# First attention of a hybrid decoder: value products once per group of four head pairs, 512 columns moving

## The chip, the core and the metric

The kernel runs on one core of a Trainium2 chip. The metric is the device time of one execution in microseconds; the value to compare is the median of three runs. TensorE (PE) multiplies and transposes, VectorE (DVE), ScalarE (ACT) and GpSimd (POOL) work on elements, SyncE (SP) issues DMAs. Each has an instruction stream of its own, carried out in order; they meet at semaphores.

## The reference

The kernel computes a whole decoder trunk of two layers on 2048 tokens and 16 learned meta tokens, width 1024: a sliding-window attention, a mixture of experts, a latent attention, a second mixture of experts, a final norm. The change lies in the first attention alone:

```python
qkv = h @ w_qkv + b_qkv              # 16 query heads, 2 key/value heads, head width 64
q, k = apply_rope(q), apply_rope(k)
# each block of 128 tokens sees: 16 meta tokens, the block before, its own block
s = jnp.where(mask, q @ k.T, NEG_INF)
m = jnp.maximum(jnp.max(s), sink)
p = jnp.exp(s - m) / (jnp.sum(jnp.exp(s - m)) + jnp.exp(sink - m))
o = p @ v
```

So a head has 16 + 256 = 272 scores for a token. Everything is f32.

## The kernel before, in words

The stages of the trunk run one after another; the first attention (`attention_a`, from L153) is the first of them, and the next one begins with its own loads when the last output of attention has been written. All is unrolled.

Tokens are cut into 17 tiles of 128 (n = 0 to 16, the first holds the meta tokens). A tile has eight steps k = 0 to 7, one for each pair of heads (one head of either key/value group, g = 0, 1), so there are 136 steps q = 8n + k. Four steps make a quad H, i = 0 to 3 within it; a tile has two quads. The work of one step passes down the engines and appears in TensorE's order at three places:

- step q: scores of the pair (L651, three products for each g, from q and k split in a high and a low part) into a PSUM bank S[q % 2]. VectorE masks, scales and takes the row maximum (L554, into z), ScalarE takes exponentials and their sum (L447, z to prob).
- after the fourth step of a quad VectorE adds the sinks' part and inverts the denominators (L515, L517), and GpSimd scales the quad's probabilities and packs those of the meta tokens into one tile, pmeta (L350, L351).
- step q + 6: TensorE transposes the pair's probabilities, four 128 by 128 blocks, into one of two PSUM banks PT[i % 2] (L665); behind the quad's fourth it transposes pmeta too (L670). VectorE copies the banks of i = 0 and 2 (L571) and pmeta's (L576), ScalarE those of i = 1 and 3 (L460), to pT in SBUF.
- step q + 7: the value products, four matmuls O += v.T @ pT (for two key blocks b and two groups g, 64 output columns of the array each, 128 columns moving, L684). Each f32 matmul shows as two records in the trace. Behind the quad's fourth, four meta products with vmeta (L693) complete the bank O, which VectorE copies out (L524, keep_o) at the start of a later step; SP stores a tile to DRAM.

Between scores and transposes each step has a job for a later tile, and all these jobs use one PSUM bank, PRJ:

| k | job on TensorE | who empties PRJ |
|---|---|---|
| 0, 1 | flip half of x of tile n + 2 (L592) | ScalarE converts (L385), VectorE takes the remainder (L468) |
| 2, 4, 7 | project x of tile n + 2 to a part of q, k, v (L606 to L608; 512, 512, 256 columns, 24 products each) | VectorE adds the bias (L477, L480) |
| 3, 5 | flip half of q of tile n + 1 (L618), rotated by GpSimd | ScalarE converts (L400), VectorE takes the remainder (L486) |
| 6 | flip k of tile n + 1 (L624) | ScalarE (L410, L411), VectorE (L495, L496) |

The job of a step starts only when the bank has been emptied: TensorE waits for the remainder (x_split, qk_low) or the bias add (added). The order within a step is written out by hand. On TensorE: scores(q), job(k), transposes(q - 6), value products(q - 7). On ScalarE: job, exponentials(q), at i = 3 the sinks' exponential (L452), copy of q - 6, at k = 5 the square of x (L393). On VectorE: at k = 3 and 7 keep_o, mask(q), at i = 3 the sinks' argument (L560), at k = 0 and 4 denominators, job, copy of q - 6. The last tiles, n = 15 and 16, have no projections; after step 135 a drain of seven more steps has transposes and value products only. The lines that place the value products:

```python
u = q - 7                                    # L671
if 0 <= u < NP:
    ...
    if i % 2: pe.wait_ge(copied_act, 2 * H + i // 2 + 1)
    else:     pe.wait_ge(copied_dve, 3 * H + i // 2 + 1)
```

Of the kernel before, what the change touches and what calls it, by code (L numbers as in the profile page):

```python
# [16 lines left out]
P = 128  # L17
# [135 lines left out]
def attention_a(nc, io, dram, keep):  # L153


    with ExitStack() as ctx:
# [32 lines left out]
        z = s.sb("z", [P, 2, 2, BAND])  # L189
        prob = s.sb("prob", [P, 3, 4, 2, BAND])  # L190
        pmeta = s.sb("pmeta", [P, 2, P])
        pT = s.sb("pT", [P, 3, 4 * P])
# [52 lines left out]

        def pv_count(q):
            return 5 * (q // 4) + q % 4 + 1

        with nc.Block() as block:
# [130 lines left out]
            def _(act):  # L380
# [53 lines left out]
                for q in range(NP + 6):  # L434
                    n, k = divmod(q, PAIRS)
                    job(n, k)
                    if q < NP:
                        H, i = divmod(q, 4)
                        act.wait_ge(masked, q + 1)
                        if q == 0:  # L440
                            act.wait_ge(w_split, DC)
                        if i == 0 and H >= 2:
                            act.wait_ge(totalled, H - 1)
                        if i == 0 and H >= 3:
                            act.wait_ge(flipped, 5 * (H - 3) + 5)
                        for g in range(2):
                            last = nc.scalar.activation(prob[:, H % 3, i, g, :], z[:, q % 2, g, :], ACT.Exp, bias=negmax[:, H % 2, 2 * i + g:2 * i + g + 1],  # L447
                                                        scale=-1.0, accum_out=psum_row[:, H % 2, 2 * i + g:2 * i + g + 1])
                        last.then_inc(exped, 1)
                        if i == 3:  # L450
                            act.wait_ge(sink_in, H + 1)
                            nc.scalar.activation(sexp[:, H % 2, :], sarg[:, H % 2, :], ACT.Exp).then_inc(sink_exped, 1)  # L452
                    u = q - 6
                    if 0 <= u < NP:
                        H, i = divmod(u, 4)
                        if i % 2:
                            act.wait_ge(flipped, flips(u))
                            if u >= 3:
                                act.wait_ge(summed, pv_count(u - 3))
                            nc.scalar.copy(pT[:, u % 3, :], PT[:, 1, :]).then_inc(copied_act, 1)  # L460
                    if k == 5 and live(n + 3):
                        square(n + 3)

            @block.vector
            def _(dve):
# [53 lines left out]
                def keep_o(H):  # L519
                    n, b = divmod(H, 2)  # L520
                    dve.wait_ge(summed, 5 * H + 5)
# [20 lines left out]

                for q in range(NP + 8):
# [3 lines left out]
                    if q < NP:  # L547
                        H, i = divmod(q, 4)
                        dve.wait_ge(scored, q + 1)
                        if q >= 2:  # L550
                            dve.wait_ge(exped, q - 1)
                        for g in range(2):
                            j = 2 * i + g
                            last = nc.vector.tensor_tensor_reduce(out=z[:, q % 2, g, :], in0=S[:, q % 2, g, 0:BAND], in1=mask[:, min(n, 2), :],  # L554
# [10 lines left out]
                    if 0 <= u < NP:  # L565
                        H, i = divmod(u, 4)
                        if i % 2 == 0:
                            dve.wait_ge(flipped, flips(u))
                            if u >= 3:
                                dve.wait_ge(summed, pv_count(u - 3))  # L570
                            nc.vector.tensor_copy(pT[:, u % 3, :], PT[:, 0, :]).then_inc(copied_dve, 1)  # L571
                        if i == 3:
                            dve.wait_ge(flipped, 5 * H + 5)
                            if H >= 2:
                                dve.wait_ge(summed, 5 * (H - 2) + 5)
# [3 lines left out]
            def _(pe):  # L579
# [60 lines left out]
                for q in range(NP + 7):  # L640
# [13 lines left out]
                    job(n, k)  # L654
                    u = q - 6
# [15 lines left out]
                    u = q - 7  # L671
                    if 0 <= u < NP:
                        H, i = divmod(u, 4)
                        m = u // PAIRS
                        if i % 2:
                            pe.wait_ge(copied_act, 2 * H + i // 2 + 1)
                        else:
                            pe.wait_ge(copied_dve, 3 * H + i // 2 + 1)
                        if i == 0 and H >= 1:
                            pe.wait_ge(o_ready, H)  # L680
                        for b in range(2):
                            tile = max(m - 1 + b, 0)
                            for g in range(2):
                                last = nc.tensor.matmul(O[HD * g:HD * g + HD, P * i:P * i + P], v[:, tile, HD * g:HD * g + HD],  # L684
                                                        pT[:, u % 3, P * (2 * g + b):P * (2 * g + b) + P],
                                                        start=(i == 0 and b == 0), stop=False, skip_group_check=True)
                        last.then_inc(summed, 1)
                        if i == 3:
                            if H == 0:
                                pe.wait_ge(vm_ready, 16 * 8)  # L690
                            pe.wait_ge(copied_dve, 3 * H + 3)
                            for a in range(4):
                                last = nc.tensor.matmul(O[:, P * a:P * a + P], vmeta[:, a, :], pmT[:, H % 2, :],  # L693
                                                        start=False, stop=True, skip_group_check=True)
                            last.then_inc(summed, 1)
# [1968 lines left out]
```

## Time and profile before

| | us |
|---|---|
| median of three runs | 3395.97 |
| lowest and highest | 3390.87, 3399.06 |
| span of the profiled execution (what lies around it is not given) | 3393.5 |
| first attention: last record of TensorE, end of the last copy of O | 602.5, 603.2 |
| TensorE busy over the span | 3126.6 (92%) |
| VectorE, ScalarE, GpSimd busy over the span | 1687.2, 1242.9, 1821.2 |

Times in a row are microseconds from the span's start. A row of the timeline gives start, length, engine, line, operation, output and inputs, and how many records are merged. A matmul's end is modelled, so its record overlaps the next; the distance from start to start tells what a block takes. PEld is the load of the stationary operand, beside PE.

### The profile page before, as it was taken

The page shows a single profiled execution, that of the slowest core. Times are in us where ns is not written, and L with a number is a line of the kernel's source. Part 1 is how long each engine was busy: PE and PEld are TensorE (multiplying, and loading weights), DVE is VectorE, ACT ScalarE, POOL GpSimd, SP SyncE. Part 2 cuts the span into 40 slices and gives each one's busy share as a digit, 9 for nine tenths or more (in the row PEclk, how much of TensorE's full clock was granted, in tenths as well). Part 3 has the DMA queues.
Part 4 walks back from the last instruction along what each step waited for, and adds up shares of the span by engine and source line. Part 5 has one row for each costly group of instructions (what it writes and reads, how often), then busy time and mean ns, then how long its engine had stood idle before and what let it go on. Part 6 is the DMA issues. An engine that isn't in the chain of part 4 may idle for free. (4 is left out here: it accounts for less than half of the span.)

```text
span 3393.5 us, 56800 instructions
## 1 busy us (share of the span) xinstructions
PE 3126.6 (92%) x19621; PEld 2484.2 (73%) x19621; DVE 1687.2 (50%) x4096; ACT 1242.9 (37%) x2675; POOL 1821.2 (54%) x1447
## 2 busy tenths in 40 slices
PE   6999999899599998799799999999998996999992
PEld 4788887688598897799566666666665885899981
DVE  3555556577344333455365556555661564444333
ACT  2444445222123332444244444444442321332233
POOL 2555555244244443344488888888885222444434
PEclk8999999999799999899699999999998997999996
DMA  3001012644599996455602211221112643999986
GB/s 105 27 28 41 29 40 58 216 149 136 195 328 322 319 317 169 123 160 153 158 10 54 51 26 41 54 51 29 39 60 73 205 149 129 341 320 318 313 240 218
DMA packets 359641, 491.69 MB, mean 145 GB/s; under 512 B 87309, under 2 KB 286753, under 8 KB 357144
## 3 DMA queue, kind: packets, MB, share of 16 engines
q1 hardware_dynamic: 326136, 412.83, 38.7%
q0 software_dynamic: 33312, 76.43, 8.8%
q8 instruction: 104, 1.70, 0.2%
q14 instruction: 89, 0.73, 0.1%
HBM read 362.79 MB, written 135.09 MB: 147 GB/s over the span
## 5 line engine op out<-in xcount | busy, mean ns | idle before, releaser
L2185 POOL TENSOR_TENSOR keep_wg<-keep_wg,ab_pT 128x1024 f32<-128x1024 f32 (+2 forms) x320 | 597.9, 1868 | 90.7 <-ACT ab_pT L2219 48.3
L2219 ACT ACTIVATE ab_pT<-ab_S 128x512 f32<-128x512 f32 (+4 forms) x704 | 349.9, 505 | 511.8 <-PE ab_S L2317 253.7
L2246 DVE TENSOR_REDUCE ab_mx<-ab_W 128x2 f32<-128x800 f32 (+1 forms) x224 | 249.7, 1117 | 207.9 <-PE ab_W L2331 203.2
L1337 POOL DMA_INDIRECT scratch_h<-ex_y,ex_prow x65 | 104.5, 1607 | 437.2 <-ACT ex_yr L1370 258.8
L1509 PE MATMUL ex_G<-ex_xT,keep_wg 128*128 128x160 f32 x2080 | 297.3, 302 | 10.5 <-DMA ex_wu<-in_moe_w_up 10.5
L1509 PEld LDWEIGHTS ex_G<-ex_xT,keep_wg 128*128 128x128 f32 x2080 | 288.1, 192 | 12.1 <-DMA ex_wu<-in_moe_w_up 11.3
L1509 PE MATMUL ex_U<-ex_xT,ex_wu 128*128 128x160 f32 x2080 | 293.1, 299 | 0.0
L1509 PEld LDWEIGHTS ex_U<-ex_xT,ex_wu 128*128 128x128 f32 x2080 | 286.1, 190 | 0.0
L2366 PE MATMUL ab_O<-ab_pT,keep_wg 128*64 128x512 f32 (+4 forms) x1408 | 262.8, 515 | 0.0
L350 POOL TENSOR_TENSOR aa_prob<-aa_prob,aa_rden 128x1024 f32<-128x1024 f32 x68 | 127.4, 1894 | 191.6 <-DVE aa_rden L517 191.6
L1382 DVE TENSOR_TENSOR ex_wd_lo<-ex_wd,ex_wd_hi 128x2048 fp32r<-128x2048 f32 x65 | 149.0, 2292 | 160.2 <-ACT ex_wd_hi L1375 160.2
L1358 ACT ACTIVATE ex_act_g<-ex_G 128x320 f32<-128x320 f32 x65 | 28.5, 438 | 467.3 <-PE ex_U L1509 467.3
L2366 PEld LDWEIGHTS ab_O<-ab_pT,keep_wg 128*64 128x64 f32 x1408 | 93.1, 139 | 144.8 <-issue 114.6
L1340 POOL DMA_INDIRECT scratch_h<-ex_yr,ex_prow x65 | 168.8, 2597 | 19.8 <-issue 19.8
L2242 DVE CUSTOM_DVE_ANT_0 ab_junk<-ab_W,ab_mask 128x128 bf16<-128x128 f32 (+6 forms) x256 | 109.7, 466 | 125.7 <-PE ab_W L2331 124.4
L606 PE MATMUL aa_PRJ<-aa_w_hi,aa_x_hi 128*128 128x512 f32 (+1 forms) x408 | 155.5, 381 | 17.0 <-DVE aa_w_lo L531 7.8
L1466 DVE TENSOR_TENSOR ex_h<-ex_act_g,ex_U 128x320 f32<-128x320 f32 x65 | 31.7, 488 | 269.6 <-ACT ex_act_g L1358 269.6
L904 POOL TENSOR_SCALAR pr_rstd<-pr_ssq 128x1 f32<-128x1 f32 x33 | 6.4, 193 | 290.1 <-ACTq L972 290.1
L447 ACT ACTIVATE aa_prob<-aa_z,aa_negmax 128x272 f32<-128x272 f32 x272 | 139.9, 517 | 49.1 <-DVE aa_negmax L554 48.7
L607 PE MATMUL aa_PRJ<-aa_w_lo,aa_x_hi 128*128 128x512 f32 (+1 forms) x408 | 149.2, 366 | 0.0
L608 PE MATMUL aa_PRJ<-aa_w_hi,aa_x_lo 128*128 128x512 f32 (+1 forms) x408 | 148.7, 365 | 0.0
L2315 PE MATMUL ab_S<-ab_q_hi,ab_k_hi 97*128 97x512 f32 (+4 forms) x352 | 138.1, 392 | 3.6 <-ACT ab_pT L2219 2.8
(325 smaller groups left out, 7954.1 us busy)
## 6 DMA issues: line engine op xcount, KB each, us to landing
keep_wg<-in_moe_w_gate SPq DMA_DIRECT2D x65, 1024.0 KB, 8.0
ex_wu<-in_moe_w_up SPq DMA_DIRECT2D x65, 1024.0 KB, 10.7
ex_wd<-in_moe_w_down SPq DMA_DIRECT2D x65, 1024.0 KB, 12.4
scratch_h<-pr_h SPq DMA_DIRECT2D x33, 512.0 KB, 5.0
scratch_xn<-pr_xn SPq DMA_DIRECT2D x33, 512.0 KB, 2.7
pr_o<-scratch_oT SPq DMA_DIRECT2D x32, 512.0 KB, 4.7
scratch_qT<-pb_qT SPq DMA_DIRECT2D x17, 768.0 KB, 5.2
scratch_oT<-keep_wg SPq DMA_DIRECT2D x17, 512.0 KB, 2.9
```

The costliest lines, as they stand in the source:

```text
L447: last = nc.scalar.activation(prob[:, H % 3, i, g, :], z[:, q % 2, g, :], ACT.Exp, bias=negmax[:, H % 2, 2 * i + g:2 * i + g + 1], scale=- ...
L606: nc.tensor.matmul(to, x_hi[:, c, :], w_hi[:, c, w], start=(c == 0), stop=False)
L607: nc.tensor.matmul(to, x_hi[:, c, :], w_lo[:, c, w], start=False, stop=False)
L608: last = nc.tensor.matmul(to, x_lo[:, c, :], w_hi[:, c, w], start=False, stop=(c == DC - 1))
L1340: pool.indirect_dma_start(h_parts, bass.IndirectOffsetOnAxis(ap=prow[:, f.slot8, 1:2], axis=0), yr[:, f.slot4, :], None, bounds_check=QN * ...
L1382: return nc.vector.tensor_tensor(low, whole, high.bitcast(F32), ALU.subtract)
L1509: last = nc.tensor.matmul(out[:, f.slot, CAP * k:CAP * k + CAP], w[:, f.slot4, c, P * k:P * k + P], xT[:, f.slot, c, :], start=(c == 0), s ...
L2185: nc.gpsimd.tensor_tensor(to, to, pT[:, U % RING, :, 0:n], ALU.add).then_inc(added, 1)
L2219: nc.scalar.activation(pT[:, U % RING, h, 0:n], S[:, h, 0:n], ACT.Exp, scale=B_SCALE).then_inc(exped, 1)
L2246: nc.vector.reduce_max(mx[:, :, t, c:c + 1].rearrange("p h a -> p (h a)"), W[:, j % 2, :, 0:n], AX.X).then_inc(emptied, 1)
L2315: nc.tensor.matmul(to, k_hi[p % 2][0:QD + 1, h, kb], q_hi[p % 2][0:QD + 1, h, qs], start=True, stop=False)
L2366: last = nc.tensor.matmul(O[HD * h:HD * h + HD, G % 2, 512 - n:512], values(U, h), pT[:, U % RING, h, 0:n], start=(U == opens[p, g]), stop ...
```

## The change

The value products are issued once for a quad. pT becomes one buffer of [128, 4, 4, 128], (key block and group, then i, then token), into which the four copies of a quad write with a stride; so each of the four matmuls of a quad has one stationary tile of v and 512 moving columns, the tokens of four head pairs side by side. They, and the meta products behind them, stand at step q = 4H + 10 (k = 2 or 6) directly after the job and ahead of the transposes of step q - 6, which belong to the next quad's i = 0. TensorE then waits there for all copies of the quad, the copy of pmeta and O's last copy. `summed` counts quads. As pT is single, each copy of a quad waits for the value products of the quad before. The buffer z goes: VectorE's masked scores are written straight to prob, and ScalarE's exponential works in place; the waits on prob move from ScalarE to VectorE, at the first step of a quad.

```diff
-        z = s.sb("z", [P, 2, 2, BAND])
-        pT = s.sb("pT", [P, 3, 4 * P])
+        pT = s.sb("pT", [P, 4, 4, P])
...
                         if i == 0 and H >= 2:
                             act.wait_ge(totalled, H - 1)
-                        if i == 0 and H >= 3:
-                            act.wait_ge(flipped, 5 * (H - 3) + 5)
                         for g in range(2):
-                            last = nc.scalar.activation(prob[:, H % 3, i, g, :], z[:, q % 2, g, :], ACT.Exp, bias=negmax[:, H % 2, 2 * i + g:2 * i + g + 1],
+                            last = nc.scalar.activation(prob[:, H % 3, i, g, :], prob[:, H % 3, i, g, :], ACT.Exp, bias=negmax[:, H % 2, 2 * i + g:2 * i + g + 1],
                                                         scale=-1.0, accum_out=psum_row[:, H % 2, 2 * i + g:2 * i + g + 1])
...
                         if i % 2:
                             act.wait_ge(flipped, flips(u))
-                            if u >= 3:
-                                act.wait_ge(summed, pv_count(u - 3))
-                            nc.scalar.copy(pT[:, u % 3, :], PT[:, 1, :]).then_inc(copied_act, 1)
+                            if H >= 1:
+                                act.wait_ge(summed, H)
+                            nc.scalar.copy(pT[:, :, i, :], PT[:, 1, :].rearrange("p (a t) -> p a t", t=P)).then_inc(copied_act, 1)
...
-                    dve.wait_ge(summed, 5 * H + 5)
+                    dve.wait_ge(summed, H + 1)
...
+                dve.wait_ge(w_high, DC)
...
                         dve.wait_ge(scored, q + 1)
-                        if q >= 2:
-                            dve.wait_ge(exped, q - 1)
+                        if i == 0 and H >= 2:
+                            dve.wait_ge(exped, 4 * (H - 2) + 4)
+                        if i == 0 and H >= 3:
+                            dve.wait_ge(flipped, 5 * (H - 3) + 5)
                         for g in range(2):
                             j = 2 * i + g
-                            last = nc.vector.tensor_tensor_reduce(out=z[:, q % 2, g, :], in0=S[:, q % 2, g, 0:BAND], in1=mask[:, min(n, 2), :],
+                            last = nc.vector.tensor_tensor_reduce(out=prob[:, H % 3, i, g, :], in0=S[:, q % 2, g, 0:BAND], in1=mask[:, min(n, 2), :],
...
                         if i % 2 == 0:
                             dve.wait_ge(flipped, flips(u))
-                            if u >= 3:
-                                dve.wait_ge(summed, pv_count(u - 3))
-                            nc.vector.tensor_copy(pT[:, u % 3, :], PT[:, 0, :]).then_inc(copied_dve, 1)
+                            if H >= 1:
+                                dve.wait_ge(summed, H)
+                            nc.vector.tensor_copy(pT[:, :, i, :], PT[:, 0, :].rearrange("p (a t) -> p a t", t=P)).then_inc(copied_dve, 1)
                         if i == 3:
                             dve.wait_ge(flipped, 5 * H + 5)
                             if H >= 2:
-                                dve.wait_ge(summed, 5 * (H - 2) + 5)
+                                dve.wait_ge(summed, H - 1)
                             nc.vector.tensor_copy(pmT[:, H % 2, :], PT[:, 0, 0:P]).then_inc(copied_dve, 1)
...
                     job(n, k)
+                    H, i = divmod(q - 7, 4)
+                    if 0 <= H < NH and i == 3:
+                        m = H // 2
+                        pe.wait_ge(copied_act, 2 * H + 2)
+                        pe.wait_ge(copied_dve, 3 * H + 2)
+                        if H >= 1:
+                            pe.wait_ge(o_ready, H)
+                        for b in range(2):
+                            tile = max(m - 1 + b, 0)
+                            for g in range(2):
+                                nc.tensor.matmul(O[HD * g:HD * g + HD, :], v[:, tile, HD * g:HD * g + HD],
+                                                 pT[:, 2 * g + b, :, :].rearrange("p i t -> p (i t)"),
+                                                 start=(b == 0), stop=False, skip_group_check=True)
+                        if H == 0:
+                            pe.wait_ge(vm_ready, 16 * 8)
+                        pe.wait_ge(copied_dve, 3 * H + 3)
+                        for a in range(4):
+                            last = nc.tensor.matmul(O[:, P * a:P * a + P], vmeta[:, a, :], pmT[:, H % 2, :],
+                                                    start=False, stop=True, skip_group_check=True)
+                        last.then_inc(summed, 1)
                     u = q - 6
                     if 0 <= u < NP:
...
-                    u = q - 7
-                    if 0 <= u < NP:
-                        H, i = divmod(u, 4)
-                        m = u // PAIRS
-                        if i % 2:
-                            pe.wait_ge(copied_act, 2 * H + i // 2 + 1)
-                        else:
-                            pe.wait_ge(copied_dve, 3 * H + i // 2 + 1)
-                        if i == 0 and H >= 1:
-                            pe.wait_ge(o_ready, H)
-                        for b in range(2):
-                            tile = max(m - 1 + b, 0)
-                            for g in range(2):
-                                last = nc.tensor.matmul(O[HD * g:HD * g + HD, P * i:P * i + P], v[:, tile, HD * g:HD * g + HD],
-                                                        pT[:, u % 3, P * (2 * g + b):P * (2 * g + b) + P],
-                                                        start=(i == 0 and b == 0), stop=False, skip_group_check=True)
-                        last.then_inc(summed, 1)
-                        if i == 3:
-                            if H == 0:
-                                pe.wait_ge(vm_ready, 16 * 8)
-                            pe.wait_ge(copied_dve, 3 * H + 3)
-                            for a in range(4):
-                                last = nc.tensor.matmul(O[:, P * a:P * a + P], vmeta[:, a, :], pmT[:, H % 2, :],
-                                                        start=False, stop=True, skip_group_check=True)
-                            last.then_inc(summed, 1)
```

## Rows read from the trace of the kernel before

**Rows 1.** Windows: stretch, length, busy us of PE, PEld, DVE, ACT, POOL; PEclk, DMA.

```profile
107.00:555.00 448.00, 447.88 (x3486) 361.98 (x3486) 241.70 (x777) 201.38 (x637) 245.80 (x219) 1.00 0.10 34
...
573.00:591.00 18.00, 16.71 (x164) 12.30 (x165) 12.43 (x46) 11.11 (x39) 8.21 (x6) 1.00 0.71 178
```

**Rows 2.** Timeline, first half of a tile: start us, us, engine, line, operation, records.

```profile
297.84 0.66 PE L592 MATMUL aa_PRJ<-aa_ident,aa_x 128*128 128x128 f32 x4
...
300.03 0.66 PE L592 MATMUL aa_PRJ<-aa_ident,aa_x 128*128 128x128 f32 x4
...
302.32 0.50 PE L606 MATMUL aa_PRJ<-aa_w_hi,aa_x_hi 128*128 128x512 f32 x1
...
307.90 0.60 PE L665 MATMUL aa_PT<-aa_ident,aa_prob 128*128 128x128 f32 x4
...
308.43 0.66 PE L684 MATMUL aa_O<-aa_pT,aa_v 128*64 128x128 f32 x8
...
309.01 1.16 PE L693 MATMUL aa_O<-keep_wg,aa_vmeta 128*128 128x128 f32 x8
...
310.10 0.39 PE L651 MATMUL aa_S<-aa_k_hi,aa_q_hi 64*128 64x272 f32 x2
...
310.67 0.66 PE L618 MATMUL aa_PRJ<-aa_ident,keep_wg 128*128 128x128 f32 x4
...
312.85 0.50 PE L606 MATMUL aa_PRJ<-aa_w_hi,aa_x_hi 128*128 128x512 f32 x1
```

**Rows 3.** Timeline of TensorE, second half of the same tile and the next flip.

```profile
320.13 0.66 PE L618 MATMUL aa_PRJ<-aa_ident,keep_wg 128*128 128x128 f32 x4
...
325.36 0.39 PE L606 MATMUL aa_PRJ<-aa_w_hi,aa_x_hi 128*128 128x256 f32 x1
...
330.03 0.66 PE L592 MATMUL aa_PRJ<-aa_ident,aa_x 128*128 128x128 f32 x4
```

**Rows 4.** Timeline of ScalarE and VectorE behind the first flip of x.

```profile
298.54 0.59 ACT L385 CAST aa_x_hi<-aa_PRJ 128x512 fp32r<-128x512 f32 x1 [1.16 <-PE aa_PRJ L592]
...
298.80 0.16 DVE L515 TENSOR_TENSOR aa_den<-aa_psumrow,aa_sexp 128x8 f32<-128x8 f32 x1
...
299.18 0.67 DVE L468 TENSOR_TENSOR aa_x_lo<-aa_PRJ,aa_x_hi 128x512 fp32r<-128x512 f32 x1
```

**Rows 5.** Timeline of VectorE and ScalarE, from the first projection to the second.

```profile
308.10 0.75 DVE L477 SCALAR_TENSOR_TENSOR keep_wg<-aa_PRJ,aa_rstd,keep_wg 128x512 f32<-128x512 f32 x1 [4.74 <-PE aa_PRJ L608]
...
308.76 0.68 DVE L571 COPY aa_pT<-aa_PT 128x512 f32<-128x512 f32 x1
...
310.21 0.69 DVE L524 COPY keep_wg<-aa_O 128x512 f32<-128x512 f32 x1 [0.76 <-PE aa_O L693]
...
310.82 0.49 DVE L554 CUSTOM_DVE_ANT_0 aa_z<-aa_S,aa_mask,aa_negsinks 128x272 f32<-128x272 f32 x1
...
311.65 0.08 DVE L554 DVE_READ_ACCUMULATOR2_ANT aa_negmax<- 128x1 f32 x1
...
311.98 0.69 DVE L486 TENSOR_TENSOR aa_q_lo<-aa_PRJ,aa_q_hi 128x512 fp32r<-128x512 f32 x1
...
312.87 0.20 ACT L452 ACTIVATE aa_sexp<-aa_sarg 128x8 f32<-128x8 f32 x1
```

**Rows 6.** Timeline of ScalarE behind the second flip of q.

```profile
321.30 0.53 ACT L447 ACTIVATE aa_prob<-aa_z,aa_negmax 128x272 f32<-128x272 f32 x1
...
322.33 0.57 ACT L460 COPY aa_pT<-aa_PT 128x512 f32<-128x512 f32 x1
```

**Rows 7.** Timeline of TensorE in the second attention: value products of 512 columns.

```profile
2020.03 3.65 PE L2366 MATMUL ab_O<-ab_pT,keep_wg 128*64 128x512 f32 x16
...
2023.62 0.45 PE L2315 MATMUL ab_S<-first_q_hi,first_k_hi 97*128 97x400 f32 x1
```

**Rows 8.** Timeline of TensorE, end of the stage: meta products of two successive quads.

```profile
570.00 1.16 PE L693 MATMUL aa_O<-keep_wg,aa_vmeta 128*128 128x128 f32 x8
...
578.96 1.16 PE L693 MATMUL aa_O<-keep_wg,aa_vmeta 128*128 128x128 f32 x8
```

More of the change, by code:

```diff
@@ L244, in flips @@
             return 5 * (u // 4) + u % 4 + 1
-        def pv_count(q):
-            return 5 * (q // 4) + q % 4 + 1
         with nc.Block() as block:
```

## The prediction

> **What bounds the kernel now.** Read the windows first. From 107 to 555 us, the steady part of the first attention, TensorE is busy 447.88 of 448.00 us at a granted clock of 1.00, VectorE 241.70 and ScalarE 201.38 [rows 1]. That looks like a stage which any product taken from TensorE shortens. The timeline says more: a matmul's record runs on past the start of the next block, so short waits don't show as idle time, and what counts is when blocks start. One token tile is eight steps, and takes from 297.84 to 330.03, 32.19 us [rows 2, 3]. I read the starts of the tile's jobs, each of which uses the one PRJ bank, and set beside them the ScalarE and VectorE records that hand the bank on [rows 4 to 6]. The reader is to see how little lies between. x's first half is flipped at 297.84, ScalarE converts it at 298.54, VectorE's remainder ends at 299.85, and the second half is flipped at 300.03. A handover takes about 0.05 us (conversion ends 299.13, remainder starts 299.18), so 0.13 us is spare. TensorE only just covers these chains, and a part of its cover is the value products.
>
> **What the value products cost.** Now a step has one block of eight records (four f32 matmuls of 128 columns), 308.43 to 309.01: 0.58 us [rows 2]. After, a quad has one block of eight records of 512 columns in place of four such blocks. The second attention has the same form, f32, 64 output columns, 512 moving: sixteen records from 2020.03 to the next block at 2023.62, 3.59 us [rows 7]. Let s be the streaming of eight wide records and l a block's lead-in: s/4 + l = 0.58 and 2s + l = 3.59 give s = 1.72 and l = 0.15. The new block is 1.87 us against 2.32, so TensorE saves 0.45 us a quad, 34 times, 15 us: only lead-ins go, since the same columns stream. The lower bound is the nearest other wide product, the projection's, 24 in 302.32 to 307.90, 0.23 us each [rows 2]: 0.15 + 4 × 0.23 = 1.07. I take 1.87, whose row has the same operand types and shape.
>
> A row against a rule: four narrow pairs of records take about as long as one wide pair. The Trainium skill, TensorE: Matmul & The Clock Gate, section Back-to-back issue gap, gives about 81 ns for 128 columns and 131 ns for 512 in a sustained stream, and so speaks for the change. By it (an estimate) 16 matmuls of 1.30 us would become four of 0.52 us, the block 0.67 us, and the total about 3393 us; the rows of f32 don't show that gain.
>
> **What moves.** In the steps of a quad's i = 0, 1, 2 the block leaves its place behind the transposes. All of it, and the meta products with it, goes ahead of the transposes of the step that is k = 2 or 6 of a tile. Beside rows 2 and 3 I set the new order, block by block, with 0.58 for an old value block, 1.09 meta products (309.01 to 310.10), 0.53 transposes, 0.57 scores:
>
> 1. *x flips to first projection, steps 0 and 1.* Before 4.48 us (297.84 to 302.32 [rows 2]). Two blocks go, but each half needs its chain: 299.85 − 297.84 + 0.05 = 2.06 [rows 4], twice, 4.12. Gain 0.36, where 1.16 left.
> 2. *First to second projection, steps 2 to 4.* Before 10.53 (302.32 to 312.85 [rows 2]). Projection 5.58, values 1.87, meta 1.09: the transposes start at 8.54, and q's flip at 8.54 + 0.53 + 0.57 = 9.64. VectorE now does in one row what it did in the shadow of the old order: copy of these transposes from 8.54 + 0.60 + 0.05 = 9.19, 0.60 (a record of 0.68 overlaps the next by 0.08); O's copy 0.61 (310.21 to 310.82); mask and sink argument 1.16 (310.82 to 311.98); then the remainder of q 0.69, and 0.05: 12.30 [rows 5]. Loss 1.77. Without this queue q's own chain (311.98 − 310.67 + 0.69 + 0.05 = 2.05) would allow 11.69.
> 3. *Second projection to q's second flip.* One block goes and nothing waits: VectorE's bias add ends 0.95 us after the transposes' start (307.90 to 308.10 + 0.75 [rows 2, 5]), and the flip comes 0.53 + 0.57 = 1.10 after it. Gain 0.58.
> 4. *q's second flip to third projection, steps 5 to 7.* Before 5.23 (320.13 to 325.36 [rows 3]). The value block now waits for ScalarE's copy of the transposes just before it, with only scores and one flip between. Behind step 4's projection VectorE adds from 0.20 after the transposes' start (308.10 − 307.90), copies 0.66 later, and masks 0.60 after that: 0.36 after the flip at 0.53 + 0.57. Mask 0.91 (to the readout's end, 311.73 [rows 5]), 0.04, exponentials 1.03 (321.30 to 322.33), copy 0.57, 0.05 [rows 6]: the value block starts at 2.96. Then 1.87, 1.09, 0.53, 0.57: 7.02. Loss 1.79. What queues behind the waiting block on TensorE is the meta products, the transposes and step 7; for the transposes wait VectorE's copy, O's copy and the mask of step 7, which the third projection covers.
> 5. *Third projection to the next flip.* One block goes, nothing waits: gain 0.58.
>
> A tile comes out at −0.36 + 1.77 − 0.58 + 1.79 − 0.58 = +2.04 us; 14 tiles have the full set of jobs: +28.6. The first, whose values start only in its last step, gains 0.6.
>
> **The end of the stage** has no projections to hide in. A quad takes 570.00 to 578.96, 8.96 us [rows 8]. After, from the transposes of i = 0, held behind the meta products: copy from 0.65, O's copy 1.25, mask 1.86, exponentials 2.81, sink exponential 3.84 to 4.04 [rows 5], denominators to the next VectorE work 0.38 [rows 4], so copy of i = 2 at 4.46, mask 5.06, exponentials 6.01, copy of i = 3 7.04, values 7.66, and 1.87 + 1.09 later the next i = 0: 10.62. That is +1.66, and the last two tiles and the drain hold five quads: +8.3.
>
> **Edits at nothing.** The mask's product goes straight to prob instead of z: same shape, in SBUF both. Its wait for the exponentials of two steps before goes; the new waits, at a quad's first step, are for transposes three quads back, issued three steps earlier. Copies into the strided pT: the same 512 elements, hidden where the chains above don't count them; bounded by a copy's 0.68 either way. Their wait for the values comes with the transposes that follow the values in TensorE's order. GpSimd (245.80 of 448 us [rows 1]) and SP's queue keep their work: no DMA is added or moved.
>
> **Sum.** 28.6 − 0.6 + 8.3 = +36.3 on the profiled span of 3393.5 us: 3429.8. The profile gives the span and not what lies around it; it is 2.5 us under the median of the runs, inside their spread. With that 2.5 I forecast 3432 us, +1.1%.
>
> **Rivals.**
> - *TensorE alone sets the stage* (the other side): the chains have room, nothing new waits, and 34 × 0.45 comes off: 3396 − 15 = 3381. For it: VectorE and ScalarE about half idle [rows 1]. Against: 0.13 us spare before the second flip. It decides at the waits added per tile: below 0.9 us the kernel gains, and I count 2.9. 5%.
> - *The two queues overlap:* VectorE's and ScalarE's row of work slips into gaps, so only each bank's own chain remains. Segment 2 ends at 11.69 (+1.16), the value block of segment 4 starts one flip (0.16) after 2.05: 2.21 + 4.06 = 6.27 (+1.04). A tile +0.68, 14 of them 9.5, the end half of its 8.3: 3409. Against: both engines work in order. 11%.
> - *Wide products stream faster than I take:* 1.07 instead of 1.87. A tile then loses 2.04 − 1.60 = 0.44, the end 5 × 0.86: 3396 + 6.2 + 4.3 − 0.6 = 3406. Against: rows 7. 3%.
> - *The clock falls in the end's new waits:* TensorE's work in a quad there, 4 × 1.1 + 2.96 = 7.4 us, would take twice that at the 1.2 GHz level, of which 3.2 us of waiting is cover: 5 × 4.2 = 21 more, 3453. Against: from 573 to 591 TensorE waits already (16.71 busy of 18) at 1.00 [rows 1]. 4%. The Trainium skill, same page, section HAM oscillation, warns that idle gaps between bursts bring the half clock back.
>
> **How the numbers follow.** 77% for the forecast and its uncertainty (four waits a tile, each good to some 0.2 us, 14 tiles: ±11). The range reaches from the overlapping queues, 3409, to 3446, and leaves out what TensorE alone and a fallen clock give. A difference under 0.2%, 6.8 us, can't be told from none here. Faster 5% (the first rival), the same 4% (a part of the second and third rivals that goes further), slower 91%.
>
> **What would show it.** In the profile after: the value block at 1.8 to 1.9 us; the tile's period, from flip to flip, near 34.2; the second projection 12.3 after the first, with VectorE's copy, O's copy, mask and remainder back to back ahead of it; the value block of step 6 starting just behind ScalarE's copy, about 3 us after q's second flip; 10.6 us a quad at the end. A period of 31.3 with those gaps absent, or a value block near 1.1 us, would make the prediction wrong.

## The result, and the profile after

The changed kernel takes 3427.43 us (median of four runs, 3416.78 to 3430.05) where the kernel before takes 3393.42 us (3388.27 to 3399.06) on the same chip: a ratio of 1.0097, 95% interval 1.0077 to 1.0116. By the ratio the change costs 33 us; forecast were 3432 us and +36.3.

The windows first (columns as in [rows 1]), for the steady part and for a stretch at the end of the stage:

```profile
107.00:555.00 448.00, 415.83 (x2667) 310.10 (x2667) 221.43 (x731) 193.29 (x603) 231.25 (x210) 1.00 0.10 32
...
600.00:620.00 20.00, 14.99 (x76) 7.71 (x76) 9.62 (x38) 10.00 (x36) 8.21 (x6) 0.72 0.60 143
```

TensorE was busy for all but 0.12 us of the first stretch [rows 1]; now it stands idle for 32.2 us of it, at the same granted clock of 1.00. TensorE's instructions grouped by line, same stretch, say who ended that idle time (busy us and mean ns, then idle us just before the group and its releasers):

```profile
L603 PE MATMUL aa_PRJ<-aa_w_hi,aa_x_hi 128*128 128x512 f32 (+1 forms) x319 | 117.5, 368 | 15.6 <-DVE aa_q_lo L480 11.9 <-DVE aa_x_lo L462 3.7
...
L662 PE MATMUL aa_O<-aa_pT,aa_v 128*64 128x512 f32 x214 | 51.9, 605 | 6.6 <-ACT aa_pT L454 6.6
...
L589 PE MATMUL aa_PRJ<-aa_ident,aa_x 128*128 128x128 f32 x104 | 17.1, 286 | 5.1 <-DVE aa_x_lo L462 5.1
...
L621 PE MATMUL aa_PRJ<-aa_ident,keep_wg 128*128 128x128 f32 x13 | 3.9, 302 | 4.9 <-DVE aa_q_lo L480 4.9
```

These are the waits that the prediction placed: x's remainder ahead of the second flip and of the first projection, q's remainder ahead of the second projection, ScalarE's copy ahead of the value products of step 6. The last line was not among them: k's flip waits for q's second remainder too. It stands just ahead of the value products of step 6, so its wait lies within theirs. The idle time alone doesn't give the loss, since a record overhangs the next block, so I read one tile by its starts, as in [rows 2, 3]:

```profile
306.14 0.66 PE L589 MATMUL aa_PRJ<-aa_ident,aa_x 128*128 128x128 f32 x4
...
308.20 0.66 PE L589 MATMUL aa_PRJ<-aa_ident,aa_x 128*128 128x128 f32 x4 [0.40 <-DVE aa_x_lo L462]
...
310.25 0.50 PE L603 MATMUL aa_PRJ<-aa_w_hi,aa_x_hi 128*128 128x512 f32 x1 [0.29 <-DVE aa_x_lo L462]
...
315.96 1.94 PE L662 MATMUL aa_O<-aa_pT,aa_v 128*64 128x512 f32 x8
317.83 1.16 PE L669 MATMUL aa_O<-keep_wg,aa_vmeta 128*128 128x128 f32 x8
318.82 0.60 PE L682 MATMUL aa_PT<-aa_ident,aa_prob 128*128 128x128 f32 x4
...
319.94 0.66 PE L615 MATMUL aa_PRJ<-aa_ident,keep_wg 128*128 128x128 f32 x4
...
322.50 0.50 PE L603 MATMUL aa_PRJ<-aa_w_hi,aa_x_hi 128*128 128x512 f32 x1 [0.90 <-DVE aa_q_lo L480]
...
329.18 0.66 PE L615 MATMUL aa_PRJ<-aa_ident,keep_wg 128*128 128x128 f32 x4
...
332.14 1.94 PE L662 MATMUL aa_O<-aa_pT,aa_v 128*64 128x512 f32 x8 [0.52 <-ACT aa_pT L454]
...
336.11 0.39 PE L603 MATMUL aa_PRJ<-aa_w_hi,aa_x_hi 128*128 128x256 f32 x1
...
340.17 0.66 PE L589 MATMUL aa_PRJ<-aa_ident,aa_x 128*128 128x128 f32 x4
```

| segment of a tile, us | before | predicted | after |
|---|---|---|---|
| x's flip to first projection | 4.48 | 4.12 | 4.11 |
| first to second projection | 10.53 | 12.30 | 12.25 |
| second projection to q's second flip | 7.28 | 6.70 | 6.68 |
| that flip to third projection | 5.23 | 7.02 | 6.93 |
| third projection to next flip | 4.67 | 4.09 | 4.06 |
| tile | 32.19 | 34.23 | 34.03 |

The value block takes 1.87 us (315.96 to 317.83, and 332.14 to 334.01, where the meta products start). VectorE between the first and the second projection, answering to [rows 5]:

```profile
319.46 0.69 DVE L568 COPY aa_pT<-aa_PT 128x512 f32<-128x512 f32 x1 [2.64 <-PE aa_PT L682]
320.07 0.68 DVE L518 COPY keep_wg<-aa_O 128x512 f32<-128x512 f32 x1
320.67 0.49 DVE L551 CUSTOM_DVE_ANT_0 aa_prob<-aa_S,aa_mask,aa_negsinks 128x272 f32<-128x272 f32 x1
...
321.76 0.68 DVE L480 TENSOR_TENSOR aa_q_lo<-aa_PRJ,aa_q_hi 128x512 fp32r<-128x512 f32 x1
```

VectorE stood idle for 2.64 us until the transposes behind the value block came; then copy, O's copy, mask and remainder follow without a gap, and the second projection starts 0.06 us after the remainder ends.

The two profiled executions add up. The last copy of O ends at 603.20 before and at 638.31 after (637.62 + 0.69): +35.1. The first tile starts at 76.12 and 74.01, −2.1; that start lies between 72.4 and 76.1 over all profiles of this study, whatever the kernel. The first tile gains 0.57 (28.57 to 28.00). The next 13 tiles take 418.69 and 442.22 us, +23.5, 1.81 each. What follows, the last full tile and the end, takes 79.82 and 94.08: +14.3. The rest of the program takes 2790.3 and 2789.5.

### The profile page after: what moved, and what is told of

Same layout as the page of the kernel before. It is cut to its first block and busy times, and to the rows that moved or that the text cites. A ratio compares the mean times of both kernels' runs of the same rounds, so it can differ in the third digit from the quotient of the medians.

```text
span 3427.8 us, 55067 instructions
## 1 busy us (share of the span) xinstructions
PE 3118.4 (91%) x18805; PEld 2444.0 (71%) x18805; DVE 1681.0 (49%) x4096; ACT 1244.0 (36%) x2675; POOL 1819.8 (53%) x1447
## 5 line engine op out<-in xcount | busy, mean ns | idle before, releaser
L441 ACT ACTIVATE aa_prob<-aa_prob,aa_negmax 128x272 f32<-128x272 f32 x272 | 140.0, 517 | 77.8 <-DVE aa_negmax L551 74.1
```

Of the source, the lines that this page charges most:

```text
L441: last = nc.scalar.activation(prob[:, H % 3, i, g, :], prob[:, H % 3, i, g, :], ACT.Exp, bias=negmax[:, H % 2, 2 * i + g:2 * i + g + 1], s ...
```

## The experiments

Each ratio is against the kernel before on the same chip, with its 95% interval; the kernel before took 3391.33 us on the chip of the first four experiments and 3390.46 us on that of the last four. Two theories stood against each other throughout: that the value products' place, as cover for hand-over chains, sets the loss; and that the other edits (buffers, waits, order) do.

**Only the buffer edits.** The kernel before, with z gone and the waits moved as in the change; the value products stay.

```diff
-        z = s.sb("z", [P, 2, 2, BAND])
...
-                            last = nc.scalar.activation(prob[:, H % 3, i, g, :], z[:, q % 2, g, :], ACT.Exp, bias=negmax[:, H % 2, 2 * i + g:2 * i + g + 1],
+                            last = nc.scalar.activation(prob[:, H % 3, i, g, :], prob[:, H % 3, i, g, :], ACT.Exp, bias=negmax[:, H % 2, 2 * i + g:2 * i + g + 1],
...
-                            last = nc.vector.tensor_tensor_reduce(out=z[:, q % 2, g, :], in0=S[:, q % 2, g, 0:BAND], in1=mask[:, min(n, 2), :],
+                            last = nc.vector.tensor_tensor_reduce(out=prob[:, H % 3, i, g, :], in0=S[:, q % 2, g, 0:BAND], in1=mask[:, min(n, 2), :],
```

> The kernel before, with one part of the change alone: masked scores go straight to prob, z goes, and the waits on prob move to VectorE; value products and their order stay those of before. Theory (the loss comes from waits that the moved value block uncovers): no difference, 3393 us within 7, a tile 32.19 us. Rival (the in-place buffer and its waits cost): part of the 34 us shows, 3400 or more, and the tile grows by over 0.3 us.

Measured: 3391.05 against 3391.33, ratio 0.9999 (0.9989 to 1.0009). A tile takes 32.18 us:

```profile
295.64 0.66 PE L592 MATMUL aa_PRJ<-aa_ident,aa_x 128*128 128x128 f32 x4
...
327.82 0.66 PE L592 MATMUL aa_PRJ<-aa_ident,aa_x 128*128 128x128 f32 x4
```

The edit costs nothing that can be told. The loss lies in the rest of the change: the products' form and place, with the single strided pT that belongs to them.

**The block behind the transposes.** The changed kernel, with value and meta products moved behind the transposes of the same step.

```diff
                     job(n, k)
-                    H, i = divmod(q - 7, 4)
-                    if 0 <= H < NH and i == 3:
...
-                        last.then_inc(summed, 1)
                     u = q - 6
...
+                    H, i = divmod(q - 7, 4)
+                    if 0 <= H < NH and i == 3:
...
+                        last.then_inc(summed, 1)
```

> The changed kernel with the value block and meta products behind the transposes of q - 6 instead of ahead of them; same instructions otherwise. Theory: in step 6 the transposes run while ScalarE copies, so the wait ahead of the value block shrinks from 0.66 to about 0.1 us; the wait ahead of the second projection stays, since O's copy still comes late; a tile 33.5 instead of 34.03, and 3418 to 3421 us. Rival (TensorE's own work, or the wide products, set the time): the same instructions give the same time, 3427 us, tile 34.03.

Measured: 3421.94, ratio 1.0094 (1.0077 to 1.0111); a tile 33.66 us.

```profile
319.16 0.50 PE L603 MATMUL aa_PRJ<-aa_w_hi,aa_x_hi 128*128 128x512 f32 x1 [0.98 <-DVE aa_q_lo L480]
...
325.84 0.66 PE L615 MATMUL aa_PRJ<-aa_ident,keep_wg 128*128 128x128 f32 x4
...
328.82 1.94 PE L678 MATMUL aa_O<-aa_pT,aa_v 128*64 128x512 f32 x8
...
332.35 0.38 PE L603 MATMUL aa_PRJ<-aa_w_hi,aa_x_hi 128*128 128x256 f32 x1
```

The value block of step 6 starts 2.98 us after q's second flip, as it did (2.96): ScalarE's copy sets it, and the transposes now use a part of that time. From the flip to the third projection it is 6.51 us, not 6.93. The wait at the second projection stays, 0.98 us. So the place ahead of the transposes is a fifth of a tile's loss (0.37 of 1.84, a little less than the 0.5 expected), and the order of the two blocks is not the main cause. In the total, 0.9 us above its range, the interval overlaps that of the changed kernel.

**O's copy at the end of VectorE's step.** The changed kernel, with one line moved.

```diff
                     n, k = divmod(q, PAIRS)
-                    if q % 4 == 3 and q >= 11:
-                        keep_o((q - 11) // 4)
...
                             nc.vector.tensor_copy(pmT[:, H % 2, :], PT[:, 0, 0:P]).then_inc(copied_dve, 1)
+                    if q % 4 == 3 and q >= 11:
+                        keep_o((q - 11) // 4)
```

> The changed kernel with one line moved on VectorE: O's copy (keep_o) stands at the end of its step instead of the start, so it no longer delays mask and remainder of q ahead of the second projection. Theory: first to second projection shrinks by about 0.45 us from 12.25, a tile is 33.6, the total 3419 to 3422 us. Rival (q's own chain through ScalarE sets the second projection): 12.25 stays, 3427 us.

Measured: 3415.42, ratio 1.0070 (1.0054 to 1.0086); a tile 33.59 us. TensorE and VectorE ahead of the second projection:

```profile
315.62 0.66 PE L615 MATMUL aa_PRJ<-aa_ident,keep_wg 128*128 128x128 f32 x4
...
317.68 0.50 PE L603 MATMUL aa_PRJ<-aa_w_hi,aa_x_hi 128*128 128x512 f32 x1 [0.40 <-DVE aa_q_lo L480]
```

```profile
316.93 0.69 DVE L480 TENSOR_TENSOR aa_q_lo<-aa_PRJ,aa_q_hi 128x512 fp32r<-128x512 f32 x1
317.54 0.68 DVE L518 COPY keep_wg<-aa_O 128x512 f32<-128x512 f32 x1
```

The projection now starts 2.06 us after q's flip instead of 2.56 (319.94 to 322.50): the wait falls from 0.90 to 0.40, and what is left is q's own chain, flip, conversion, remainder. So of that wait 0.5 us is VectorE's queue and 0.4 us the chain itself without its cover. The tile is as expected, but the total fell 3.6 us under its range. Of these, 2.1 are the kernel before on this chip (3391.33 against 3393.42). The profile can't settle the rest: it is of the slowest of the four runs (3424.19), and its stage, counted from the first flip, takes 559.94 us against 564.30 in the changed kernel.

**ScalarE's copy ahead of its exponentials,** in the steps whose copy the value block waits for.

```diff
                     job(n, k)
+                    if q % 4 == 1:
+                        copy(q - 6)
                     if q < NP:
...
-                            nc.scalar.copy(pT[:, :, i, :], PT[:, 1, :].rearrange("p (a t) -> p a t", t=P)).then_inc(copied_act, 1)
+                    if q % 4 != 1:
+                        copy(q - 6)
```

> The changed kernel with one line moved on ScalarE: in the steps k = 1 and 5 the copy of the transposes goes ahead of the exponentials. Theory: the value block of step 6 starts 2.2 to 2.3 us after q's second flip instead of 2.96, that stretch to the third projection takes 6.2 instead of 6.93, a tile 33.3, a quad at the end about 1 us less, the total 3410 to 3415 us. Rival (the wait at the value block is cover that is lost elsewhere, or the wide products set it): 3427 us and a tile of 34.03.

Measured: 3411.89, ratio 1.0054 (1.0037 to 1.0072); a tile 33.44 us.

```profile
327.60 0.66 PE L619 MATMUL aa_PRJ<-aa_ident,keep_wg 128*128 128x128 f32 x4
...
329.75 0.30 PE L625 MATMUL aa_PRJ<-aa_ident,keep_wg 128*128 128x128 f32 x1 [0.38 <-DVE aa_q_lo L484]
329.98 1.94 PE L666 MATMUL aa_O<-aa_pT,aa_v 128*64 128x512 f32 x8
...
333.94 0.39 PE L607 MATMUL aa_PRJ<-aa_w_hi,aa_x_hi 128*128 128x256 f32 x1
```

The value block starts 2.38 us after the flip, not 2.96, and directly behind k's flip; from the flip to the third projection it is 6.34. Each is a little more than expected (2.2 to 2.3, and 6.2). What holds it now is k's flip, which waits for q's remainder because both use the PRJ bank: again the chain with nothing to cover it.

**Both moves together.**

> The changed kernel with both moves, O's copy last in VectorE's step and ScalarE's copy ahead of the exponentials in steps 1 and 5. Theory: the two waits are separate and add: tile 34.03 - 0.44 - 0.58 = 33.0 us, total 3398 to 3404 us. It stays above before, because the flips' own chains have lost their cover. Rival (one wait only moves to the next place): the tile stays at 33.4, 3409 us or more.

Measured: 3404.90, ratio 1.0039 (1.0024 to 1.0054); a tile 32.97 us (298.76 to 331.73).

```profile
298.76 0.66 PE L593 MATMUL aa_PRJ<-aa_ident,aa_x 128*128 128x128 f32 x4
...
331.73 0.66 PE L593 MATMUL aa_PRJ<-aa_ident,aa_x 128*128 128x128 f32 x4
```

The moves take 0.44 and 0.59 off a tile alone and 1.06 together: the two waits add. The total is 0.9 us above its range. With the two queues out of the way a tile is still 0.78 us longer than before, though TensorE has 0.9 us less to do in it; what remains is what the uncovered chains cost. That is what tells the forecast from its rival of overlapping queues, by which the order in the two queues would not have mattered.

**How much of the value products is cover.** The kernel before without the value products; its output lacks them.

```diff
-                        for b in range(2):
...
-                                last = nc.tensor.matmul(O[HD * g:HD * g + HD, P * i:P * i + P], v[:, tile, HD * g:HD * g + HD],
...
-                        last.then_inc(summed, 1)
+                        pe.sem_inc(summed, 1)
...
-                                                        start=False, stop=True, skip_group_check=True)
+                                                        start=True, stop=True, skip_group_check=True)
```

> The kernel before with the value products left out (their counts are still raised; the meta products stay), so the output lacks them. This measures how much of a block of 0.58 us is work and how much is cover. Rival (TensorE's work alone sets the stage): 8 blocks of 0.58 go from a tile, 32.19 to 27.5 us, and 34 x 2.33 = 79 us from the total, 3312 us. Theory (only the blocks behind the second and third projection and the two with the meta products are worth their length, the other four leave their chains behind): a tile 29.9 us, about 40 us off, 3352 us.

Measured: a tile takes 29.60 us, and the stage ends at 561.21 instead of 603.20, −42.0.

```profile
280.83 0.66 PE L592 MATMUL aa_PRJ<-aa_ident,aa_x 128*128 128x128 f32 x4
...
282.88 0.66 PE L592 MATMUL aa_PRJ<-aa_ident,aa_x 128*128 128x128 f32 x4 [0.40 <-DVE aa_x_lo L468]
...
310.43 0.66 PE L592 MATMUL aa_PRJ<-aa_ident,aa_x 128*128 128x128 f32 x4
```

Eight blocks of 0.58 us, 4.64 us a tile, are gone, and the tile gains 2.59, near the theory's 29.9 us and far from the rival's 27.5: 2.05 us of them only filled the time of chains. Of the 42.0 us, 1.2 are an earlier start of the first tile (74.93 against 76.12).

The total missed its expectation: 3393.45 against 3390.46, ratio 1.0009. The rest of the program took 2832.5 us in place of 2790.3, and the trace shows where. Behind the second mixture of experts stands a further block of an expert's tokens (`expert_block`), which runs only if the router's counts call for it. Before, it doesn't run: from GpSimd's last scatter of the experts to its first instruction of the final norm it is 8.9 us (3337.46 to 3346.34). Without the value products it runs once, and the same stretch takes 52.5 us (3294.45 to 3346.96):

```profile
3307.60 0.99 POOL L2442 DMA_INDIRECT eb_x<-scratch_xn,eb_slot  x1 [11.61 <-DMA eb_slot<-scratch_slot]
...
3346.96 0.10 POOL L2530 MEMSET fi_half<- 128x1 f32 x1 [9.93 <-issue]
```

So a kernel whose data differ ahead of a router can take another path behind it, and only the stage is compared.

**The clock at the end.** The changed kernel, with six transposes of the identity into the free PRJ bank in two of every four steps of the last tile and the drain: the step with the value block, ahead of it, and the step before.

```diff
                     H, i = divmod(q - 7, 4)
+                    if q >= PAIRS * (NT - 1) and q % 4 in (1, 2):
+                        for a in range(6):
+                            nc.tensor.transpose(PRJ[:, P * (a % 4):P * (a % 4) + P], ident[:, :], ident[:, :])
                     if 0 <= H < NH and i == 3:
```

> The changed kernel with six extra transposes of the identity into the idle PRJ bank in each step with i = 1 or 2 of the last tile and the drain, ahead of the wait of the value block. They take 0.75 us each time and fall into waits of 1 to 1.7 us. If the end is longer than my 8.3 us because the clock falls there (value blocks of 3.7 us at 604 and 617 us, granted 0.72 from 600 to 620), the granted clock stays at 1.00, those blocks take 1.9 us, and the stage ends 3 to 5 us earlier. If the clock has no part, nothing is gained or the end grows by up to 0.75 us a step.

The end in the changed kernel, without them:

```profile
596.46 0.60 PE L682 MATMUL aa_PT<-aa_ident,aa_prob 128*128 128x128 f32 x4
...
604.43 3.68 PE L662 MATMUL aa_O<-aa_pT,aa_v 128*64 128x512 f32 x8 [0.94 <-ACT aa_pT L454]
...
609.43 0.60 PE L682 MATMUL aa_PT<-aa_ident,aa_prob 128*128 128x128 f32 x4
...
617.04 3.68 PE L662 MATMUL aa_O<-aa_pT,aa_v 128*64 128x512 f32 x8 [1.49 <-ACT aa_pT L454]
...
622.53 0.61 PE L682 MATMUL aa_PT<-aa_ident,aa_prob 128*128 128x128 f32 x4
```

and with them, the window and the same blocks:

```profile
600.00:620.00 20.00, 17.61 (x129) 11.69 (x127) 11.22 (x40) 9.47 (x34) 8.21 (x6) 1.00 0.55 135
```

```profile
596.03 0.60 PE L685 MATMUL aa_PT<-aa_ident,aa_prob 128*128 128x128 f32 x4
...
603.99 1.94 PE L665 MATMUL aa_O<-aa_pT,aa_v 128*64 128x512 f32 x8 [0.69 <-ACT aa_pT L454]
...
606.86 0.60 PE L685 MATMUL aa_PT<-aa_ident,aa_prob 128*128 128x128 f32 x4
...
614.47 1.94 PE L665 MATMUL aa_O<-aa_pT,aa_v 128*64 128x512 f32 x8 [0.69 <-ACT aa_pT L454]
...
617.34 0.60 PE L685 MATMUL aa_PT<-aa_ident,aa_prob 128*128 128x128 f32 x4
```

The value blocks' records are 3.68 us without and 1.94 us with the transposes, two quads take 12.97 and 13.10 us without, 10.83 and 10.48 with them, and the granted clock is 0.72 and 1.00 over the same 20 us. From the same flip of x ahead of the end (510.23 and 509.79) to the end of the stage (638.31 and 633.97) it is 128.08 us without and 124.18 with them. So the clock stood at its 1.2 GHz level for a part of the changed kernel's end, and that cost 3.9 us in this execution. The total, 3422.75 (1.0101, 1.0086 to 1.0117), can't tell so little. What went ahead of the first fall: from 598 to 602 us TensorE was busy 2.57 of 4 us at a granted clock of 1.00, from 602 to 606 it was granted 0.51. From 606 to 610 it was busy throughout (0.64), and from 610 to 614 it had 1.00 again.

The other variants show slow value blocks in their ends as well: one in the run with the block behind the transposes (2.83 us for six of its eight records), one with ScalarE's copy moved (3.68), one with both moves (3.35), four with O's copy moved (2.98, 3.68, 3.37, 3.61). Each kernel was profiled once, so how far the number of slow blocks goes with the kernel, and how far with the execution, stays open.

**The products where the chains have lost their cover.** Still wide, but a quad's block in three pieces (first key block, second key block, meta products), each placed behind or ahead of a step's transposes where TensorE waited; pT double, v a ring of five tiles, O copied at the start of steps 2 and 6. `value(H, b)` issues the two products of one key block, `meta(H)` the meta products.

```diff
-        pT = s.sb("pT", [P, 4, 4, P])
+        pT = s.sb("pT", [P, 2, 4, 4, P])
...
+                    if k == 2 and 0 <= 2 * n - 3 < NH:
+                        keep_o(2 * n - 3)
+                    if k == 6 and 0 <= 2 * n - 2 < NH:
+                        keep_o(2 * n - 2)
...
                     job(n, k)
+                    H = 2 * n - 3
+                    if 0 <= H < NH and k == 0:
+                        value(H, 0)
+                    H = 2 * n - 2
+                    if 0 <= H < NH and k == 5:
+                        value(H, 1)
                     u = q - 6
...
+                    H = 2 * n - 3
+                    if 0 <= H < NH and k == 0:
+                        value(H, 1)
+                    if 0 <= H < NH and k == 1:
+                        meta(H)
+                    H = 2 * n - 2
+                    if 0 <= H < NH and k == 3:
+                        value(H, 0)
+                    if 0 <= H < NH and k == 5:
+                        meta(H)
```

> The changed kernel with the value products still 512 columns wide, but in three pieces (two key blocks, 0.9 us each, and the meta products, 1.09 us) put where a chain has lost its cover: behind x's first flip and its transposes (step 0) and behind the transposes of step 1 for the odd quad of the tile before, behind the transposes of step 3 and on either side of those of step 5 for the even one. pT is double, v is a ring of five tiles to make room, O is copied at the start of steps 2 and 6. Theory: TensorE saves 0.45 us a quad and no new wait arises but 0.2 to 0.6 us a tile: tile 31.8 to 31.9 us, 3381 to 3386 us, faster than both kernels. Rival (wide products bring nothing, or the chains need the narrow blocks): a tile of 32.2 or more, 3391 us or more.

Measured: 3378.50 (3374.91 to 3379.93), ratio 0.9962 (0.9948 to 0.9975), 12 us under the kernel before and 2.5 us under the expected range. This one is faster than both kernels.

```profile
322.28 0.66 PE L591 MATMUL aa_PRJ<-aa_ident,aa_x 128*128 128x128 f32 x4
322.87 1.08 PE L646 MATMUL aa_O<-aa_pT,aa_v 128*64 128x512 f32 x4
323.88 0.66 PE L692 MATMUL aa_PT<-aa_ident,aa_prob 128*128 128x128 f32 x4
...
326.04 0.66 PE L591 MATMUL aa_PRJ<-aa_ident,aa_x 128*128 128x128 f32 x4
...
349.87 0.39 PE L605 MATMUL aa_PRJ<-aa_w_hi,aa_x_hi 128*128 128x256 f32 x1 [0.18 <-DVE aa_k_lo L490]
...
353.95 0.66 PE L591 MATMUL aa_PRJ<-aa_ident,aa_x 128*128 128x128 f32 x4
```

A tile takes 31.67 us. x's second flip comes 3.76 us after the first and waits for nothing; one wait of 0.18 us is left. The stage ends at 589.74 instead of 603.20, 13.5 us earlier: 1.3 from an earlier start, 0.6 from the first tile, 9.1 from the next 13 tiles (409.59 against 418.69; 2.8 of it in the first of them, where the moved products have only begun), and 2.5 from what follows. A full tile gains 0.52 us. A piece takes 1.01 us (322.87 to 323.88), not the 0.9 expected, so a quad's value products take 2.02 where four narrow blocks took 2.32. Wide products thus save time on TensorE, if less in two pieces than in one (0.30 instead of 0.45 us a quad), and the saving comes through once no chain is left bare. Narrow products in the same places were not run, so no run splits the gain between width and place.

## Why the prediction was right, point by point

- **Price of the wide block.** 1.87 us predicted from the second attention's row [rows 7], 1.87 measured. The estimate from the Trainium skill, TensorE: Matmul & The Clock Gate, section Back-to-back issue gap, was 0.67 us; the f32 rows here don't bear it out. With 1.87 and the 3.59 of [rows 7], eight wide records stream for 1.72 us behind a lead-in of 0.15; the narrow block's 0.58 less that lead-in is 0.43, a quarter, so the streaming grows with the columns.
- **Segments 1 to 5.** Right to within 0.09 us each (table above). The mechanism of segment 2, VectorE's queue plus the chain, is shown by the moved copy of O: 0.5 us of the wait went, 0.4 stayed. That of segment 4 is shown by the moved copy of ScalarE, which brings the value block from 2.96 to 2.38 us behind the flip. The largest miss is the meta products ahead of transposes: 0.99 us (317.83 to 318.82, 334.01 to 335.00), where I took 1.09, their distance to a block of scores. In segment 2 a projection of 5.71 us instead of 5.58 (310.25 to 315.96) hides that. The tile came out 0.20 us shorter: 1.84 lost, not 2.04, which is 2.8 us over 14 tiles.
- **Edits at nothing.** Shown for the in-place scores (0.9999). The strided copies were not run alone; they keep their size (0.69 and 0.56 us here, 0.68 and 0.57 in [rows 5, 6]).
- **End of the stage.** Mis-sized: +8.3 predicted, +12.4 measured (the last stretch's 14.3 less one tile's 1.84). Without the fall of the clock it is 12.4 − 3.9 = 8.5, and two quads at 1.00 took 10.83 and 10.48 us where 10.62 were predicted. The step that failed is the reason given against the fallen clock, that TensorE waited at 1.00 already [rows 1]; it now waits longer in a quad, and the granted clock was 0.72. That rival was right in its mechanism and too dear: it took the clock down for all five quads, 21 us, and only two of them show it. The Trainium skill, same page, section HAM oscillation, warns that idle gaps between bursts bring the half clock back. The trace agrees in direction, at 3.9 us; that section's example is a wait for DMA between bursts, while the waits ahead of the slow blocks here are 0.94 and 1.49 us, and no run here varies their length alone.
- **TensorE alone** did not hold: the kernel is slower, and the products' removal gave 2.59 of 4.64 us. In the spread version, where the chains are covered, TensorE's work does set nearly all of the tile: one wait of 0.18 us is left.
- **The sum.** −0.6 + 13 × 1.81 + 14.3 = 37.2 against 36.3: the shorter tiles (25.4 us lost where 28.6 were predicted) and the longer end (12.4 for 8.3) nearly cancel, and that the sum came out so close is luck. Less the 2.1 us of the earlier start that is the 35.1 of the profile; the median moved by 34.0.

## What to carry to other kernels

A block on the busiest engine is also the time in which the other engines hand a buffer on; before moving or merging blocks, write down for each handover what stands between its first and its last instruction, and what the chain needs. Read starts, not busy shares: this stage was 100% busy, and 2 of the 4.6 us of value products in a tile were cover. Here merging paid when the merged work was cut and put where the waits are, and cost when it was put where it was ready.

## What the runs showed of the hardware

- With f32 operands and 64 output columns, eight records of 512 moving columns take 1.87 us, and eight of 128 take 0.58 with their lead-in: merging saved 0.45 us of 2.32. Two pieces of four wide records take 1.01 us each, together 0.15 more than the block in one.
- In the changed kernel the granted clock fell to a mean of 0.72 between 600 and 620 us, where TensorE waited for 0.94 and 1.49 us ahead of its value blocks and was busy 14.99 of 20 us, and a value block's record nearly doubled (1.94 to 3.68). With transposes of the identity into an unused bank, busy 17.61 of 20 us, it was 1.00.
